# Row order of the expert weight loads: consecutive rows on each partition, or every 128th row, with the transpose of the hidden values moved from VectorE to TensorE

**Trace summary.** One profiled execution on the slowest core, in us unless ns is written; L12 is line 12 of the kernel. 1 busy time (PEld: TensorE's weight loads), 2 busy tenths in 40 slices (PEclk: granted clock), 3 DMA queues, 4 the chain that ended last, 5 costly groups with the idle time before them and its releaser, 6 DMA issues.

```text
span 1501.1 us, 15831 instructions
## 1 busy us (share of the span) xinstructions
PE 1065.2 (71%) x6826; PEld 570.6 (38%) x6826; DVE 446.9 (30%) x820; ACT 292.7 (19%) x492; POOL 110.2 (7%) x97
## 2 busy tenths in 40 slices
PE   6998999788998888666566565665565665655655
PEld 5886777465996775211111011111111110111112
DVE  5545656645595643011011011010110110110103
ACT  5335566344423431000000000000000000000001
POOL 1003400400522100000000000000000000000000
PEclk8999999898998988988888788788887888888788
DMA  9355067156517195999999999999999999999994
GB/s 313 128 198 195 18 244 278 33 228 225 190 42 204 16 390 227 430 428 429 427 430 428 429 429 427 429 429 428 428 429 427 428 430 428 429 428 428 430 428 189
DMA packets 70445, 486.76 MB, mean 324 GB/s; under 512 B 13831, under 2 KB 21544, under 8 KB 42472
## 3 DMA queue, kind: packets, MB, share of 16 engines
q1 hardware_dynamic: 69320, 484.71, 79.2%
q10 hardware_dynamic: 1056, 1.05, 0.2%
HBM read 484.69 MB, written 1.05 MB: 324 GB/s over the span
## 4 chain that ended last, share of the span: by engine, by line
DMA 57%; PE 30%; DVE 6%; ACT 3%; issue 2%; POOL 1%; SPq 0%; DVEq 0%; ACTq 0%
DMA ring<-in_expert_w 46%; PE ps L256 29%; DMA late<-in_expert_w 8%; DMA ring<-in_w_in 1%; DMA ring<-in_l_w_in 1%; DVE ring_r L311 1%; POOL hT L653 1%; DVE late L397 1%; DMA late<-in_rpb 1%; DVE hT L401 1%; ACT ring_r L303 1%; POOL hT L655 0%; ACT S L979 0%; DVE S L903 0%; SPq L1225 0%
## 5 line engine op out<-in xcount | busy, mean ns | idle before, releaser
L256 PE MATMUL ps<-ring,hT 128*32 128x512 f32 x688 | 115.1, 804 | 90.2 <-DMA ring<-in_expert_w 90.2
L256 PE MATMUL ps<-ring,G 128*32 128x512 f32 x672 | 113.9, 812 | 81.0 <-DMA ring<-in_expert_w 81.0
L256 PE MATMUL ps<-late_r,ring_r 128*128 128x256 f32 x832 | 154.5, 287 | 8.6 <-DVE hT_r L414 6.7
L256 PEld LDWEIGHTS ps<-late_r,ring_r 128*128 128x128 f32 x832 | 131.8, 192 | 12.0 <-issue 11.2
L256 PE MATMUL ps<-hT_r,ring_r 128*128 128x256 f32 x400 | 114.3, 286 | 0.0
L256 PE MATMUL ps<-U_r,ring_r 128*128 128x256 f32 x480 | 107.6, 285 | 0.1
L256 PE MATMUL ps<-late,U 128*128 128x256 f32 (+2 forms) x402 | 86.8, 505 | 22.4 <-DMA late<-in_expert_w 11.8
L311 DVE TENSOR_TENSOR ring_r<-ring,ring_r 128x2048 fp32r<-128x2048 f32 (+1 forms) x36 | 81.6, 2274 | 64.7 <-ACT ring_r L303 64.7
L256 PE MATMUL ps<-late,G 128*32 128x512 f32 (+1 forms) x384 | 66.6, 774 | 41.3 <-DMA late<-in_expert_w 41.2
L303 ACT ACTIVATE ring_r<-ring 128x2048 fp32r<-128x2048 f32 (+1 forms) x43 | 80.8, 1897 | 56.5 <-DMA ring<-in_l_w_in 30.7
L256 PEld LDWEIGHTS ps<-ring,hT 128*32 128x32 f32 x688 | 21.7, 130 | 181.8 <-DMA ring<-in_expert_w 142.5
(11 more groups left out here) (288 smaller groups left out, 1295.1 us busy)
## 6 DMA issues: line engine op xcount, KB each, us to landing
ring<-in_expert_w SPq DMA_DIRECT2D x128, 2048.0 KB, 40.9
late<-in_expert_w SPq DMA_DIRECT2D x64, 2048.0 KB, 40.9
ring<-in_w_mod SPq DMA_DIRECT2D x12, 2048.0 KB, 7.7
ring<-in_l_w_in SPq DMA_DIRECT2D x9, 2048.0 KB, 8.1
ring<-in_w_in SPq DMA_DIRECT2D x5, 2048.0 KB, 7.8
ring<-in_l_w_out SPq DMA_DIRECT2D x4, 2048.0 KB, 11.4
ring<-in_w_out SPq DMA_DIRECT2D x2, 2048.0 KB, 12.1
ring<-in_l_w_in SPq DMA_DIRECT2D x2, 1024.0 KB, 9.2
```

What stands on the lines that cost most here:

```text
L256: mm = lambda e, o, l, r, st, sp_=True, sk=False: e.matmul(o, l, r, start=st, stop=sp_, skip_group_check=sk)
```

**Old kernel.**

| | before |
|---|---|
| median of 3 executions (lowest to highest) | 1502.18 us (1501.06 to 1502.97) |
| the profiled execution | 1502.97 us, span 1501.1 us |
| TensorE matmul / weight load | 1065.2 us (71%) / 570.6 us (38%) |
| VectorE, ScalarE, GpSimd | 446.9 us (30%), 292.7 us (19%), 110.2 us (7%) |
| bytes moved by DMA | 486.76 MB, mean 324 GB/s |
| chain that ended last | DMA 57%, TensorE 30%, VectorE 6%, ScalarE 3% |

**Computes.**

```python
def expert_choice_ffn(h, w_router, w1, w3, w2):
    # h (B, L, D); w1, w3 (E, D, F); w2 (E, F, D); D = 1024, F = 2048, E = 16
    cap = EC_CAPACITY * L // N_EXPERTS                      # 32
    aff = jax.nn.softmax((h @ w_router).astype(jnp.float32), axis=-1)
    gate, idx = lax.top_k(jnp.swapaxes(aff, 1, 2), cap)
    xe = h[b_idx, idx]
    a = jnp.einsum('becd,edf->becf', xe, w1)
    u = jnp.einsum('becd,edf->becf', xe, w3)
    y = jnp.einsum('becf,efd->becd', jax.nn.silu(a) * u, w2)
    y = y * gate[..., None].astype(y.dtype)
    return jnp.zeros_like(h).at[b_idx, idx].add(y)
# ... and at the end of the block:
    x = x + g2 * expert_choice_ffn(h2, router_w[l], expert_w1[l], expert_w3[l], expert_w2[l])
    return rmsnorm(x, final_norm_g)
```

**Modification.** W1, W3 and W2 are loaded with row c*128+p on partition p, so a load takes two (W1, W3) or four (W2) separate rows for each partition, which lie 128 rows apart. A row of W1 or W3 has 8 KB, one of W2 has 4 KB. The tokens are then copied from PSUM as they lie. The hidden values are transposed by four 128x128 transposes on TensorE into PSUM bank 6 and copied to `ht` by ScalarE; VectorE's strided transpose is gone. TensorE waits for VectorE's product (`me_h3`) and for the scatter to leave bank 6 ahead of the transposes.

```diff
@@ act_tokens
-            o = V[:, t * 1024:(t + 1) * 1024].rearrange("q (k p) -> q k p", k=8)[:, :, 16 * c0:16 * c0 + 64]
-            e.activation(o, bank[2 + n % 2][:, :].rearrange("q (p k) -> q k p", k=8), ACT.Copy).then_inc(s["rt_hc"], 1)
+            e.activation(V[:, t * 1024 + c0 * 128:t * 1024 + c0 * 128 + 512], bank[2 + n % 2][:, :], ACT.Copy).then_inc(s["rt_hc"], 1)
@@
-    rowv = lambda w_: w_.rearrange("(p c) n -> p c n", p=128)
+    rowv = lambda w_: w_.rearrange("(c p) n -> p c n", p=128)
@@ act_expert_h
-            e.wait_ge(s["me_h4"], ex - 1)
+            e.wait_ge(s["me_ht"], ex - 1)
@@ dve_expert_h
-        e.wait_ge(s["me_h3"], ex + 1)
-        if ex >= 2:
-            e.wait_ge(s["me_pc"], 12 * ex - 12)
-        e.transpose(ht[ex % 2].rearrange("p (r j) -> p r j", j=32), h.rearrange("p (m r) -> p r m", r=16)).then_inc(s["me_h4"], 1)
@@ pe_expert_t
+        e.wait_ge(s["me_h3"], ex + 1)
+        if ex:
+            e.wait_ge(s["me_sc"], 8 * ex - 2)
+        else:
+            e.wait_ge(s["rt_xa"], 4)
+        for j in range(4):
+            k = e.transpose(bank[6][:, j * 128:(j + 1) * 128], hs[ex % 2][:, j * 128:(j + 1) * 128], c_("ident"))
+        k.then_inc(s["me_ht"], 1)
@@ act_expert_t
+        e.wait_ge(s["me_ht"], ex + 1)
+        if ex >= 2:
+            e.wait_ge(s["me_pc"], 12 * ex - 12)
+        e.activation(ht[ex % 2], bank[6][:, :], ACT.Copy).then_inc(s["me_h4"], 1)
@@ pe_expert_out
-                    k = mm(e, bank[4 + half][32 * j:32 * j + 32, :], ht[ex % 2][:, (4 * fq + j) * 32:(4 * fq + j + 1) * 32],
+                    k = mm(e, bank[4 + half][32 * j:32 * j + 32, :], ht[ex % 2][:, j * 128 + fq * 32:j * 128 + fq * 32 + 32],
```

More of the change, by code:

```diff
@@ L73 @@
 rt_p rt_d rt_a rt_tr rt_h rt_hc rt_top rt_sl rt_gm rt_x rt_xa rt_xd
-me_pc me_h1 me_h2 me_h3 me_h4 me_gx me_gt me_sg me_y0 me_y1 me_sp me_sc
+me_pc me_h1 me_h2 me_h3 me_ht me_h4 me_gx me_gt me_sg me_y0 me_y1 me_sp me_sc
 out0 out1
```

**Forecast.** The prediction took the full DMA engines to bound the expert stage; 8.1 us for W1 and W3 plus 13.4 us for W2 gave 21.5 us, so 1523.7 us, lowered to 1520 us, between 1501 and 1533 us.

**Effect.** The edit cost 1.4% of the run time.

The changed kernel takes 1524.18 us (median of 4, 1520.89 to 1525.15) against 1502.58 us (median of 4, 1501.06 to 1503.46): 21.6 us longer, a ratio of 1.0141 with a 95% interval of 1.0124 to 1.0158. The profiled execution took 1525.17 us, its span is 1523.4 us.

A forecast was written before the change was run, and what follows sets the result against it.

The forecast's parts named there:

- The DMA engines bound the expert stage: Expert stage, about 580 to 1482 us: DMA engines full, share 1.01 at 428 to 429 GB/s, moving 402.7 MB.
- Loads of 8 KB pieces: Expert stage, W1 and W3 (268.4 MB): at 423.5 GB/s instead of 429, their loads take 8.1 us longer.
- The two short stretches: Parts of this kernel already loading rows of 8 KB with full DMA engines, at 421 and 426 GB/s.
- its own sum: Whole kernel: 21.5 us longer, so 1523.7 us, before going a little lower because the stretches were short.
- a fixed cost per piece: Expert stage, W2 (134.2 MB): 4 KB pays three sevenths of 0.233 us per MB, 0.100, so 13.4 us longer.
- the rule: Each piece costs a fixed time, scaled from the step from 429 to 390 GB/s, 0.233 us per MB at 2 KB.
- Moving the transpose to TensorE should not show: Per expert, VectorE loses 1.05 us, TensorE gains an estimated 2 us but has some 80 us in 200 to spare.
- The loads are queued some 42 us ahead: Expert stage: loads were queued 41.9 us before, so TensorE being 2 us late starves no buffer.
- The tail after the last load stays: End of the kernel, after the last load: its length does not change.
- The strongest way to another end: Expert stage: deep queue hides piece cost, weights still at 429 GB/s or slightly more, 1501 us; chance of same time 0.20.
- The sum of 21.5 us: Expert stage: predicted added time, 8.1 us for W1 and W3 plus 13.4 us for W2.
- The two price terms: Expert stage, cost of smaller pieces: 8.1 us for W1 and W3 in 8 KB, 13.4 us for W2 in 4 KB.

**Why the prediction was right, and where it was off.**

The main cause of the 21.6 us is that the same 402.7 MB of expert weights reach SBUF in smaller pieces while the DMA engines are full. With the change's transposes and order of work kept, but whole pieces of 16 KB, the kernel took 1505.84 us, no measurable change from the kernel before (ratio 1.0007, 0.9988 to 1.0026). With the cut into 8 KB and 4 KB pieces alone, and the order of contraction that goes with it, the kernel before took 1527.2 us against 1503.48 us.

1. *The DMA engines bound the expert stage, so their rate sets its length.* This held. In both kernels the engines' share is full (1.01 and 1.02 in the trace's stretches), the rate falls from 428 to 419 GB/s, and the stage, from the first expert's matmuls to those of the last load, grows from 904.7 to 925.9 us.

2. *Loads of 8 KB pieces, from earlier stages of the same kernel at 421 and 426 GB/s, price W1 and W3 at 8.1 us.* The mechanism held, the size was a little low: these loads take 4.97 us where they took 4.89, or 422 GB/s for 2.097 MB, which is 10.2 us over 128 loads. The two short stretches averaged 423.5 GB/s. The forecast then went below its own sum, to 1520 us, because the stretches were short. That correction went the wrong way: over the whole stage the pieces of 8 KB cost more than the stretches had said, and the sum of 1523.7 us was nearer to the 1524.18 us measured.

3. *With a fixed cost per piece, the 390 GB/s of 2 KB pieces puts W2 at 13.4 us for its 4 KB pieces.* This held: 5.09 us per load, 0.20 us more over 64 loads, 12.8 us. With W2 alone in 4 KB pieces the kernel before took 1519.8 us, 16.3 us more (11.6 to 22 by the interval of the ratio). With W2 cut to 2 KB in the kernel before, a load took 5.40 us, or 388 GB/s, beside the 390 that an earlier stage had shown, and the kernel 1534.29 us, 30.8 us more where the rule gave 31. The Trainium skill, "DMA: Bandwidth & Descriptors", section "iDMA fabric — 4 AXI ports for 8 engines, asymmetric across TPBs", has 408.7 GB/s for a stream of loads with 4 KiB rows that SyncE issues in 1 MiB transfers; the loads of W2 here, of 2 MiB in 4 KB pieces, went at 2.097 MB in 5.09 us, 412 GB/s, which agrees within 1%. The same page of the Trainium skill, section "Why small descriptors are slow (HBM only)", speaks of a fixed overhead per packet on the way through a DMA engine, and of joining descriptors as worth it only at 256 B or less. The direction agrees; here a piece costs some 9 ns, an estimate from the loads' times, which still shows at 8 KB.

4. *Moving the transpose to TensorE should not show.* This held. The run with whole pieces keeps it and loses nothing. TensorE gained 10 us of transposes over 16 experts and ScalarE 9.6 us of copies, together 1.2 us per expert where 2 had been estimated, in time in which both would otherwise wait.

5. *The loads are queued some 42 us ahead, so a TensorE that is 2 us late starves no buffer.* The conclusion held, but the loads no longer lie so far ahead. In the kernel after, a load is issued 29 us before it lands (median), not 40.9. SyncE spends 4.6 us in the issuing instruction in the median instead of 0.33. The engines still had work throughout (share 1.02), so no cost of this shows.

6. *The tail after the last load stays.* This missed in the profiled execution: it took 21.5 us instead of 19.0, because TensorE's granted clock there was 0.71 on the mean, not 1.00. Whether the change has a part in it is not shown. Of the profiled kernels with transposes on TensorE both ended low, the changed one and the one with whole pieces at 0.71. Of the four with VectorE's transpose three ended at 1.00, but the one with W2 in 2 KB pieces at 0.64, so TensorE's transposes are not needed for it. One profiled execution of each kernel is too few to tell more.

7. *The strongest way to another end, that a deep queue hides the cost of a piece.* It does not: pieces of 8 KB went no faster in 900 us of full streaming (422 GB/s) than in the short stretches (421 and 426).

The sum of 21.5 us came out as 21.6. The two price terms, 23.0 us by the loads against 21.5, cover nearly all of it; the 2.5 us of the tail and the 1.5 us gained ahead of the experts nearly cancel, and nine of the loads land before the first expert starts, so theirs is not paid. That sum and time agree to 0.1 us is luck in part: one term was 2.1 us too low, another 0.6 us too high, and the kernel before itself moved by 0.9 us between two sets of runs (1502.58 and 1503.48 us).

What stays open is what the time per piece consists of. The added time lies in the packets' own records (29.8 us more per engine for the same bytes), not in gaps between them; whether a packet waits there for HBM, for its descriptor or for the engine itself, no run told apart. Nor was the size of a piece told apart from the jump in address that comes with each new piece.

**What to carry to other kernels.**

Where a stage is bound by DMA, look at bytes per second and at the size of the connected pieces, not at the busy share: the share was full in both kernels while the rate differed by 2%. The order of a contraction is free, so give each partition rows that lie behind one another in HBM and let the other operand follow; both a transpose on VectorE and one on TensorE with strided columns served pieces of 16 KB here. Stretches in which the same kernel already moves pieces of the new size give the price before the change is built, if roughly: here they gave 8.1 us where 10.2 were lost.

**What the runs showed of the hardware that was not expected.**

With smaller pieces fewer loads lie in the queue. The page's medians from issue to landing, of the kernel before, of the kernel after, and of the kernel before with W2 in 2 KB pieces (KB of each load, us to landing):

```profile
ring<-in_expert_w SPq DMA_DIRECT2D x128, 2048.0 KB, 40.9
```

```profile
ring<-in_expert_w SPq DMA_DIRECT2D x128, 2048.0 KB, 29.3
```

```profile
ring<-in_expert_w SPq DMA_DIRECT2D x128, 2048.0 KB, 27.1
```

With the change's transposes but whole pieces it is 40.9 us, as in the kernel before. The issuing instruction of the kernel before and then of the kernel after (shortest, median and longest in ns):

```profile
L1460 SPq DMA_DIRECT2D ring<-in_expert_w x128: 327/328/5082, 457.0 to 1436.7; - x128
```

```profile
L1459 SPq DMA_DIRECT2D ring<-in_expert_w x128: 367/4612/11103, 455.7 to 1468.6; - x128
```

The trace does not show what SyncE waits for inside it; that the queue takes a limited number of pieces and holds SyncE until there is room is an inference. Between 700 and 1480 us SyncE still waits 360.5 us for buffers that TensorE has to free, so issuing is not what limits the rate. Whether an engine that also had other instructions to run would lose this time was not tried.

The tail's clock differs between the profiled executions. The stretch from the last landing to the end of the matmuls that follow it, in the kernel before, in the kernel after, in the changed kernel with whole pieces, and in the kernel before with W2 in 2 KB pieces:

```profile
1482.10:1491.50 9.40, 7.92 (x48) 4.00 (x48) 4.59 (x10) 4.97 (x10) 0.00 (x0) 1.00 0.00 0
```

```profile
1501.90:1513.50 11.60, 10.54 (x48) 5.76 (x48) 4.37 (x10) 4.70 (x10) 0.00 (x0) 0.71 0.01 1
```

```profile
1483.50:1495.30 11.80, 10.70 (x48) 5.47 (x48) 4.40 (x10) 4.73 (x10) 0.00 (x0) 0.71 0.01 1
```

```profile
1510.30:1523.20 12.90, 11.68 (x48) 5.98 (x48) 4.51 (x10) 4.85 (x10) 0.00 (x0) 0.64 0.00 0
```

The 48 matmuls keep TensorE busy for 7.92, 10.54, 10.70 and 11.68 us at a mean granted clock of 1.00, 0.71, 0.71 and 0.64; a mean below 1.00 means that TensorE was at times at the lower of its two levels, 1.2 instead of 2.4 GHz. In all four TensorE had spent the stage in short groups between loads. From the last load's matmuls to the end it took 18.97, 21.51, 21.7 and 22.7 us, so this moves the end by 2.5 to 3.8 us, as much as a small change might. Where such ends are compared, the stage ahead of them is better compared by itself.
